# Attention loops of four layers: scores one step ahead, four score banks, half the constant products

## The edit

In the four loops the scores are issued one pair (first and second layer, `ahead=2`) or one unit (fourth and fifth, `ahead=1`) earlier. The fourth and fifth layers get four score banks (4, 5, 2, 3) instead of two, and turn into the banks 0 and 1 of the group `PT` in place of the group `A`. The constant products per unit go from 2 to 1 in the first and second layer, from 4 to 2 in the fourth, from 2 to 1 in the fifth. Before the second unit's scores TensorE waits until `A` is drained, and the turning of the first mixed tile after these loops waits until `PT` and `E` are. In the fifth layer VectorE waits, from the fourth unit on, for the exponential of the unit three back before it writes that unit's place in the ring of scores.

```diff
-        E = Banks(bank[4:6], e_full, e_free)
+        E = Banks(bank[4:6] + bank[2:4], e_full, e_free)
...
-                        pT_out(u - 3, P * ((u - 3) // 8 + 1))
+                        pT_pair_out(u - 3, P * ((u - 3) // 8 + 1))
...
-                        pT_out(u - 3, P * ((u - 3) // 4 + 1))
+                        pT_pair_out(u - 3, P * ((u - 3) // 4 + 1))
...
-                for u in range(0, ahead, 2):
+                for u in range(0, ahead, 2 if paired else 1):
                     score(u)
...
-                               between=(lambda u: early_rows(0, NT, u)) if s == 0 else None, paired=True, turned=PT)
+                               between=(lambda u: early_rows(0, NT, u)) if s == 0 else None, paired=True, turned=PT, filler=1, ahead=2)
...
-                           between=lambda u: early_rows(1, LT, u), paired=True, turned=PT)
+                           between=lambda u: early_rows(1, LT, u), paired=True, turned=PT, filler=1, ahead=2)
...
+            def turn_first_clear():
+
+                PT.drained(pe)
+                E.drained(pe)
+                turn_first()
...
                 def score(u):
                     h, qt = u % 8, u // 8
                     nk = P * (qt + 1)
+                    if u == 1:
+                        A.drained(pe)
...
-                attend(LT * 8, score, lambda u, b: turn_blocks(p_ring[u % 3], u // 8 + 1, b), weigh, probs_mixed, last=turn_first)
+                attend(LT * 8, score, lambda u, b: turn_blocks(p_ring[u % 3], u // 8 + 1, b), weigh, probs_mixed, turned=PT, filler=2,
+                       last=turn_first_clear, ahead=1)
...
                 def score(u):
                     h, qt = u % 4, u // 4
                     nk = P * (qt + 1)
+                    if u == 1:
+                        A.drained(pe)
...
-                attend(LT * 4, score, turn_sum, weigh, maps_ready, filler=DENSE_PAIRED, last=turn_first)
+                attend(LT * 4, score, turn_sum, weigh, maps_ready, turned=PT, filler=1, last=turn_first_clear, ahead=1)
...
                 def soften(u):
                     h, qt = u % 4, u // 4
                     nk = P * (qt + 1)
+                    if u >= 3:
+                        seen.next(maps_ready)
```

## The program it belongs to

```python
def softmax_attend(q, k, v, mask=None, sink=None):       # first and second layer
    s = jnp.einsum('bqhgd,bkhd->bhgqk', q, k) * (Dh ** -0.5)
    ...
    p = jax.nn.softmax(s, axis=-1)
    o = jnp.einsum('bhgqk,bkhd->bqhgd', p.astype(v.dtype), v)

# fourth layer (differential): two softmax maps per head, 8 heads, 128 value columns;
# the second map is subtracted with a learned factor, then o = map @ v
# fifth layer (dilated): three score maps per head (windows 128, 512, 2048 with
# strides 1, 4, 16), 4 heads, 256 value columns:
            s = jnp.einsum('bhqd,bhqnd->bhqn', qb, kg) - slopes[g][None, :, None, None] * offs
            s = jnp.where(valid, s, NEG_INF)
            m = jnp.max(s, axis=-1, keepdims=True)
            e = jnp.where(valid, jnp.exp(s - m), 0.0)
            l = jnp.sum(e, axis=-1, keepdims=True)
            outs.append(jnp.einsum('bhqn,bhqnd->bhqd', e / l, vg))
```

## The kernel as it stood

| what | value |
|---|---|
| median of 3 runs | 1986.17 us (1984.78 to 1987.11) |
| the profiled execution | 1982.85 us, its span 1981.1 us |
| TensorE matmul busy | 1748.1 us (88%) |
| VectorE busy | 1134.5 us (57%) |
| ScalarE busy | 979.4 us (49%) |
| mean granted TensorE clock | 0.942 |
| constant products in the attention loops | 240 weight loads, 208 matmul records |
| scores of the first layer, first and last start | 316.0 and 387.2 us |
| scores of the second layer | 822.8 and 900.5 us |
| scores of the fourth layer | 1579.8 and 1618.1 us |
| scores of the fifth layer | 1744.7 and 1763.6 us |

### Its profile

The page is one execution under the profiler, slowest core; times in us unless marked ns, Lnnn a source line. Parts: engine busy times, 40 slices in busy tenths (PEclk is TensorE's granted clock), DMA queues, the critical chain, the costliest instruction groups (busy, mean ns, idle before and its releaser), DMA issues.

```text
span 1981.1 us, 25399 instructions
## 1 busy us (share of the span) xinstructions
PE 1748.1 (88%) x9958; PEld 1384.3 (70%) x10000; DVE 1134.5 (57%) x1875; ACT 979.4 (49%) x1738; POOL 102.8 (5%) x135
## 2 busy tenths in 40 slices
PE   5997879995899973898899999987999989999987
PEld 2775557773777763666799998776777757777865
DVE  2114984445688865764466667535864375455454
ACT  4222225624688865464444333533646455635563
POOL 0000100002000003100000002000000010000000
PEclk7998989998899996999799999997899999999999
DMA  8345785012999982302255554442025404514521
GB/s 313 128 189 191 268 334 213 1 64 106 370 421 421 422 318 96 107 1 86 78 181 188 190 191 170 149 170 86 1 98 188 170 1 160 191 43 168 185 83 43
DMA packets 52694, 335.89 MB, mean 170 GB/s; under 512 B 5488, under 2 KB 5488, under 8 KB 18288
## 3 DMA queue, kind: packets, MB, share of 16 engines
q1 hardware_dynamic: 46112, 310.04, 41.6%
q0 software_dynamic: 6480, 24.44, 3.2%
HBM read 305.10 MB, written 29.36 MB: 169 GB/s over the span
## 4 chain that ended last, share of the span: by engine, by line
PE 66%; DVE 14%; ACT 10%; DMA 5%; issue 3%; POOL 1%; SPq 0%; POOLq 0%; DVEq 0%; ACTq 0%
PE bank L1321 17%; PE bank L1323 16%; PE bank L1322 16%; DMA ring_float<-weights_dram 4%; DVE ring_float32r L2253 2%; ACT ring_high L698 2%; DVE hT_float L2461 1%; ACT arena_float L833 1%; ACT hT_float L746 1%; PE bank L1540 1%; PE bank L1705 1%; PE bank L1753 1%; PE bank L1697 1%; PE bank L1354 1%; PE bank L1551 1%
## 5 line engine op out<-in xcount | busy, mean ns | idle before, releaser
L2253 DVE TENSOR_TENSOR ring_float32r<-ring_float,ring_high 128x1024 fp32r<-128x1024 f32 x298 | 355.9, 1232 | 371.6 <-ACT ring_high L698 371.4
L698 ACT ACTIVATE ring_high<-ring_float 128x1024 fp32r<-128x1024 f32 x298 | 302.1, 1059 | 413.3 <-DMA ring_float<-weights_dram 410.6
L1321 PE MATMUL bank<-ring_high,x_float32r 128*128 128x512 f32 x608 | 242.7, 399 | 8.5 <-DVE mix_float32r L2292 5.1
L1322 PE MATMUL bank<-ring_float32r,x_float32r 128*128 128x512 f32 x608 | 238.9, 393 | 0.0
L1323 PE MATMUL bank<-ring_high,mix_float32r 128*128 128x512 f32 x576 | 226.7, 394 | 0.0
L1321 PE MATMUL bank<-ring_high,arena_float32r 128*128 128x512 f32 (+1 forms) x368 | 141.5, 385 | 14.4 <-DVE arena_float32r L2282 6.6
L1321 PE MATMUL bank<-Z_float32r,ring_high 128*128 128x256 f32 x512 | 145.2, 284 | 7.2 <-issue 4.2
L1323 PE MATMUL bank<-Z_float32r,ring_float32r 128*128 128x256 f32 x512 | 145.4, 284 | 0.0
L1322 PE MATMUL bank<-Z_float32r,ring_high 128*128 128x256 f32 x512 | 145.4, 284 | 0.0
L1321 PEld LDWEIGHTS bank<-ring_high,x_float32r 128*128 128x128 f32 x608 | 114.1, 188 | 42.6 <-issue 7.4
L1323 PE MATMUL bank<-ring_high,arena_float32r 128*128 128x512 f32 (+1 forms) x368 | 139.2, 378 | 0.0
(11 more groups left out here) (421 smaller groups left out, 3328.3 us busy)
## 6 DMA issues: line engine op xcount, KB each, us to landing
ring_float<-weights_dram SPq DMA_DIRECT2D x234, 1024.0 KB, 4.8
Z_float<-weights_dram SPq DMA_DIRECT2D x33, 1024.0 KB, 8.7
sent<-post_row SPq DMA_DIRECT2D x1, 11776.0 KB, 37.5
Z_float<-sent SPq DMA_DIRECT2D x23, 512.0 KB, 9.1
made<-mix_float POOLq DMA_DIRECT2D x23, 512.0 KB, 7.9
post_row<-norm_post_dram POOLq DMA_DIRECT2D x4, 512.0 KB, 4.7
small<-small_dram SPq DMA_DIRECT2D x1, 1072.0 KB, 8.8
x_float<-x_dram SPq DMA_DIRECT2D x1, 1024.0 KB, 5.3
```

Of the source, the lines that this page charges most:

```text
L698: nc.scalar.activation(ring_high[:, slot, half], ring[:, slot, half], ACT.Copy).then_inc(high_ready, 1)
L1321: nc.tensor.matmul(out, left[0], right[0], start=start, stop=False)
L1322: nc.tensor.matmul(out, left[0], right[1], start=False, stop=False)
L2253: ve.tensor_tensor(ring_low[:, slot, half], ring[:, slot, half], ring_high[:, slot, half], ALU.subtract).then_inc(low_ready, 1)
```

## On the chip

Change in run time: -1.3%.

The changed kernel takes 1960.22 us (median of four runs, 1958.7 to 1962.87) beside 1985.49 us before: a ratio of 0.9873, 95% interval 0.9856 to 0.989. That is 25.2 us less (0.0127 x 1985.49), between 21.8 and 28.6. The forecast was 1962 us, 24.5 us less.

The account below looks back on a forecast made before the run. The prediction took a ring to bound the second layer, TensorE's work the first, VectorE the fourth's later half and two score banks the fifth: 11 + 7 + 4 + 2.5 = 24.5 us off 1986.2 gives 1962 us, between 1953 and 1975.

Parts of the forecast that it names:

- Second layer, forecast 11 us: Second layer's loop: a pair falls from 5.11 us to 4.4 us, 0.7 us x 16 pairs = 11 us.
- The mechanism: Second layer: scores, maximum, exponential, copy, weighing, scores form one ring of 5.11 us; scores a pair earlier open it.
- ScalarE's mean of 3.3 us a pair: Second layer: ScalarE's share, 52.45 of 80.00 us, stays below TensorE's 4.3 us of work a pair after the change.
- First layer, forecast 7 us: First layer's loop: TensorE's work counts, busy 33.56 of 36.00 us; 0.43 x 16 pairs = 7 us, little for lookahead.
- Fourth and fifth layer, forecast 4 + 2.5 us: Fourth layer's loop gains 4 us, mostly in its earlier half; fifth's gains some 0.3 us in each of eight units, 2.5 us.
- That VectorE does, as forecast: Fourth layer, later half: VectorE is busy 19.78 of 22.00 us, so only its gaps can be closed.
- the two score banks were the limit in the fifth: Fifth layer: scores wait for VectorE to free the only two banks; four banks and one product fewer give 2.5 us.
- The way to the other side: TensorE's clock falls to 1.2 GHz for a sixth of the loops' 200 us: 35 us back, 1997 us; slower given 0.05.

Follow-up runs that it names:

- the first three experiments: Kernel before with fewer constant products alone, 1986.01 us; changed kernel with the old number of products, 1971.41 us; kernel before with second layer's loop alone changed, 1971.99 us.

## Afterwards

### Why the prediction was right, and where it was not

**The main cause.** The second layer's loop was a ring: scores, row maximum, exponential, copy of an earlier turned map, weighing, next scores. The program fixes each engine's order, so the next pair's scores stood behind a weighing that waited for a copy, which stood in ScalarE's order behind the exponential of the pair just scored. One turn adds up to 2.48 us from scores to exponential, 0.96 to the copy, 0.63 to the weighing and 1.04 to the next scores, 5.11 us. A pair took that long with four constant products in it as with two. Scores one pair ahead open the ring, and then TensorE's work sets the pair: 4.58 us with two constant products a unit, 4.15 us with one. The loop shrank from 86.4 to 72.6 us, 13.8 of the 26.0 us that the four loops lost. With this layer's loop alone changed the kernel took 1971.99 us beside 1985.97 (ratio 0.9936, interval 0.9912 to 0.9959), half of the whole gain of 25.2 us.

**Neither half of the change makes the whole gain.** With half as many constant products and nothing else the kernel took 1986.01 us beside 1985.97, no gain that stands out of the noise. The second layer's pair stayed at 5.10 us, and TensorE's wait for the copy grew from 0.25 to 0.69 us a pair, by the time of the products taken away. With the lookahead and the four banks and the old number of products it took 1971.41 us, 14.3 us less. Together they give 25.2, some 12 us more than the two apart, with an uncertainty of some 7 us (an estimate from the three intervals). In the traced loops the surplus is 7.5 us: 26.0 shorter with both, 4.2 and 14.3 with one, of which the second layer has 4.6 (13.8 beside 0.8 and 8.4). There the cause is shown: the products were hidden in a wait that the lookahead removes, and with it they cost 0.43 us a pair, their full time, in the pairs that TensorE's work sets.

**Second layer, forecast 11 us, measured 13.8.** The mechanism was right and the size off. I took 4.7 us for TensorE's work in a pair, 4.3 after, and then put the new pair at 4.4: sixteen pairs at 0.7 us. The work was 4.58 us with two products and 4.15 with one. Only while a pair also carries a part of the output weights' splitting does it take longer: 4.55 us (scores at 854.22 and 858.77 us in the changed kernel), since ScalarE then has two exponentials, two copies and 1.05 us of splitting to do, with short waits for the turning, and TensorE waits 0.33 us for it. Six of the sixteen pairs carry one. The forecast held ScalarE's mean of 3.3 us a pair to be no limit, and in these six it was one.

**First layer, forecast 7 us, measured 5.5 in the loop and 1.4 in the time.** The step was that TensorE, shown busy 33.56 of 36.00 us, is the limit there, so each removed product saves its 0.43 us a pair and the lookahead little. That step was wrong: fewer products alone took 2.4 us off the loop and not 7, while TensorE's waits for the copy, ahead of the weighing and of the gate rows' products, grew from 3.1 to 5.8 us. The lookahead alone took 1.0 us, but both 4.1 to 5.5. This looks like a milder form of the second layer's ring; with both done TensorE waits 5.0 us for exponentials ahead of its scores (L1665), which it did not before. And part seems to have come back behind the loop. The stretch up to the routing took 82.8 us in all three kernels with the old first loop, at a clock of 0.95 (before, second layer alone, fourth and fifth alone), and 84.5, 85.7, 84.5 and 84.3 us in the four with a new one, at 0.93, 0.89, 0.93 and 0.92 (the changed kernel, products alone, lookahead alone, first layer alone). The stretch from there to the second layer's loop was longer too, 348.2 to 349.2 us beside 345.9 to 347.7. Each kernel was traced once, so this is a strong hint and no proof. With the first layer's loop alone changed the kernel took 1984.69 us beside 1985.88, and the interval (0.9975 to 1.001) includes no change.

**Fourth and fifth layer, forecast 4 + 2.5 us, measured 3.4 + 3.3 in the loops.** In the fourth, products alone took 2.3 us off, the lookahead with the banks 3.4 and both 3.4 (the granted clock was 1.00 in the second case and 0.92 in the others). So behind the lookahead TensorE's work doesn't seem to set that loop. That VectorE does, as forecast, fits its 35.39 busy of 42.20 us, but no run tests it. That the two score banks were the limit in the fifth isn't shown: in the kernel before TensorE waited only 1.2 us for VectorE ahead of these scores, and no run has the banks without the lookahead. The lookahead with the banks took 1.5 us off, products alone none, and both 3.3. Changed alone, the two layers gave 8.9 us (6.4 to 11.7), somewhat more than the 5.4 us by which their loops were shorter in the trace. The fifth loop in its old form took 28.7, 31.9 and 30.2 us in three kernels, at clocks of 1.00, 0.89 and 0.94, and 25.4 and 25.5 in the new form twice, at 1.00; the traced run of the kernel before had the best of the old ones, so the trace probably understates this part.

**The way to the other side.** I gave TensorE's clock as the strongest way to lose, with 35 us at stake. If it acted, then at a tenth of that: from the end of the first loop to the start of the second, the three kernels with the old first loop took 428.7 to 430.5 us and the four with a changed one 432.7 to 433.9, among them the one that kept all its products (433.1). So it isn't the missing products alone that bring it; what else does, the runs don't settle. In the loops themselves the clock stayed at 1.00, 0.97, 0.92 and 1.00 (before 1.00, 0.97, 0.93, 1.00). It may also be part of why fewer products alone gave nothing: the median of the mean clock was 0.938 over ten runs beside 0.942 over twenty of before. Over those twenty a straight line through time and mean clock gives 0.94 us less for each 0.001 more, so the difference would be worth some 4 us, an estimate; the loops of that kernel were 4.2 us shorter in the trace. The Trainium skill, in "TensorE: Matmul & The Clock Gate", Part 1, says that "the default state is throttled, and activity releases the throttle", and that the place of a transition varies between runs of one kernel. The scatter of the mean clock below (0.937 to 0.949) agrees with the second. That thinner work brought the lower clock behind the first loop isn't shown: with the lookahead alone TensorE was busy 70.75 of 75.30 us in that loop, no less than before (71.02 of 76.30), and the clock behind it was 0.93 all the same.

That the total is so close, 24.5 us against 25.2, is partly luck: misses of both signs cancel. Changed alone, the second layer gave 12.7 us (11 forecast), the fourth and fifth 8.9 (6.5 forecast) and the first 1.4 (7 forecast), 23.0 in all.

### What to carry to other kernels

When engines hand work round and each works in a fixed order, add up one turn of the ring before counting any engine's work. While the ring sets the pace, work that stands beside it, as the constant products do, only fills a wait (5.10 us a pair with one product a unit as with two). Once it is opened by issuing the first stage earlier and the engine's own work sets the pace, every product counts in full (0.43 us a pair). Test the halves of such a change together and apart, since here no measurable gain and 14.3 us made 25.2 together. And a loop that gets shorter has its gain checked in the stretch behind it too, where the granted clock may take some back.

### What the runs showed of the hardware that was not expected

- Loops whose instructions didn't change differ between kernels by the clock: the third layer's took 88.2 us (clock 0.83) in the kernel before and in the one with the fourth and fifth layer changed, and 85.3 to 85.5 us in the five others (0.86 to 0.88). The two are those in which neither the first nor the second loop was changed. So this stretch splits as cleanly as the one behind the first loop, the other way and with as many microseconds. With one trace of each kernel either is a hint only.
- Twenty executions of the kernel before, on the chip of the first three experiments, ranged from 1978.37 to 1991.73 us, 0.7%, at mean clocks between 0.937 and 0.949.
- Where the clock fell right behind the first loop, with fewer products alone (0.79 over 8 us in place of 1.00), 32 turning products (L1385) took 5.38 us in place of 3.72.
